# Interleaving the end of one attention tile and the beginning of a later one by separate shares

**Profiler page.** The page is one execution under the profiler, slowest core; times in us unless marked ns, Lnnn a source line. Parts: engine busy times, 40 slices in busy tenths (PEclk is TensorE's granted clock), DMA queues, the critical chain, the costliest instruction groups (busy, mean ns, idle before and its releaser), DMA issues. The chain is left out here.

```text
span 3048.3 us, 61910 instructions; the slowest of 8 cores (3033.3 to 3048.3 us)
## 1 busy us (share of the span) xinstructions
PE 2522.1 (83%) x20846; PEld 1799.1 (59%) x20960; DVE 1497.3 (49%) x3594; ACT 1312.5 (43%) x3148; POOL 385.0 (13%) x584
## 2 busy tenths in 40 slices
PE   3898998989887258888868888603999999999998
PEld 2666676766662035555545555403777767777776
DVE  1444443534441176665566654202656656655664
ACT  1443333434320034667625567402445545544543
POOL 1000000000002012121221221232000000000000
PEclk9999999999995568999979899956999999999999
DMA  9511112121109502112112121297001001100100
GB/s 169 99 34 54 47 36 64 34 66 34 53 20 191 124 1 70 59 50 67 54 50 78 43 67 54 62 134 103 29 29 57 29 29 43 43 29 33 53 29 29
DMA packets 188917, 178.79 MB, mean 59 GB/s; under 512 B 62369, under 2 KB 161441, under 8 KB 188608
## 3 DMA queue, kind: packets, MB, share of 16 engines
q1 hardware_dynamic: 109456, 136.95, 14.6%
q0 software_dynamic: 79152, 37.87, 10.8%
HBM read 156.00 MB, written 56.66 MB: 70 GB/s over the span
## 5 line engine op out<-in xcount | busy, mean ns | idle before, releaser
L1261 ACT ACTIVATE s_pe<-psf 128x512 bf16<-128x512 f32 x824 | 444.3, 605 | 302.0 <-PE psf L1195 188.5
L1544 PE MATMUL psf<-s_hTF,s_wup 128*128 128x256 bf16 x2816 | 365.7, 273 | 1.2 <-ACT s_hTF L1575 1.2
L1549 PE MATMUL psf<-s_hTF,s_wup 128*128 128x256 bf16 x2816 | 365.7, 273 | 0.0
L1557 PE MATMUL psf<-s_wdn,s_uT 128*128 128x512 bf16 x1361 | 306.3, 379 | 2.5
L1544 PEld LDWEIGHTS psf<-s_hTF,s_wup 128*128 128x128 bf16 x2816 | 275.3, 98 | 37.6 <-issue 1.7
L1549 PEld LDWEIGHTS psf<-s_hTF,s_wup 128*128 128x128 bf16 x2816 | 275.4, 98 | 32.8
L360 PE MATMUL psf<-s_wr,s_hTA 128*128 128x512 bf16 x992 | 229.5, 379 | 1.7
L1557 PEld LDWEIGHTS psf<-s_wdn,s_uT 128*128 128x128 bf16 x1408 | 136.2, 98 | 155.9
L1637 DVE SCALAR_TENSOR_TENSOR s_t<-psf,s_cw,s_t 128x256 f32<-128x256 f32 x352 | 169.2, 481 | 92.0 <-ACT s_t L1588 88.5
L1195 PE MATMUL psf<-s_QT,s_KST 128*128 128x512 bf16 (+1 forms) x544 | 207.5, 398 | 3.8 <-ACT s_pe L1261 1.3
L1595 ACT ACTIVATE s_ge<-s_t,s_cb 128x256 f32<-128x256 f32 x352 | 178.8, 508 | 53.4 <-DVE s_t L1638 52.6
(11 more groups left out here) (162 smaller groups left out, 4054.2 us busy)
## 6 DMA issues: line engine op xcount, KB each, us to landing
s_xt<-x SPq DMA_DIRECT2D x64, 512.0 KB, 6.1
x_scr<-s_xt SPq DMA_DIRECT2D x32, 512.0 KB, 2.8
s_xt<-x_scr SPq DMA_DIRECT2D x32, 512.0 KB, 5.5
out<-s_osb SPq DMA_DIRECT2D x32, 512.0 KB, 3.0
s_wup<-w_up POOLq DMA_DIRECT2D x44, 256.0 KB, 16.2
hT_scr<-s_hTA SPq DMA_DIRECT2D x16, 512.0 KB, 4.8
ma_scr<-s_maT SPq DMA_DIRECT2D x16, 512.0 KB, 3.6
s_hTB<-hT_scr SPq DMA_DIRECT2D x16, 512.0 KB, 4.0
```

The costliest lines, as they stand in the source:

```text
L1261: eng.activation(out=pe_[(p - 1) % 6][:], in_=scb[(p - 1) % 3][:, :], func=AF.Exp, scale=0.125).then_inc(s_exp, 1)
L1544: ins = eng.matmul(pa[:, 2:2 + TT], lhsT=wup[:, fc, 0, kc, :], rhs=hTs[t % 2][:, kc, :], start=(kc == 0), stop=(kc == 7))
L1549: ins = eng.matmul(pb[:, 0:TT], lhsT=wup[:, fc, 1, kc, :], rhs=hTs[t % 2][:, kc, :], start=(kc == 0), stop=(kc == 7))
L1557: ins = eng.matmul(pd[:, :], lhsT=uT[:, fc, sub * 128:(sub + 1) * 128], rhs=wdn[:, fc, half * 512:(half + 1) * 512], start=(fc == 0), stop ...
```

**Timings so far.**

| | before |
|---|---|
| median of 3 runs, us | 3057.59 (3054.2 to 3284.6) |
| profiled execution, us | 3049.8 |
| span of its slowest core, us | 3048.3 |
| granted TensorE clock, mean of that core | 0.910 |
| TensorE busy (PE) | 2522.1 us, 83% |
| VectorE busy (DVE) | 1497.3 us, 49% |
| ScalarE busy (ACT) | 1312.5 us, 43% |
| GpSimd busy (POOL) | 385.0 us, 13% |

**Computes.**

```python
s = jnp.einsum('bgrtd,bgcd->bgrtc', qh, kcmp) * scale
p_cmp = softmax(where(cmask, s - slopes * dcmp, NEG)) * cmask
o_cmp = jnp.einsum('bgrtc,bgcd->bgrtd', p_cmp, vcmp)
imp = jnp.einsum('bgrtc,cj->bgtj', p_cmp, overlap)
...
_, sel_idx = lax.top_k(imp, k_eff)
...
o_sel, o_win = lax.map(block_fn, jnp.arange(NQ))
...
o = gt[0] * o_cmp + gt[1] * o_sel + gt[2] * o_win
y_b = o @ w_nsa_o
merged = sigmoid(ga) * y_a + sigmoid(gb) * y_b
x = x + merged @ w_out
```

**Patch.**

`run` had two kinds of work: the pairs, and everything else in one list of streams. At each step it took a piece whose inputs are ready from the kind that had done the smaller share of its work, and within the second kind the beginning's streams stood before the end's. Now there are three kinds, pairs, beginning and end, each with its own share, and the ready piece of the kind with the smallest share is taken. Nothing else differs; the same instructions are issued in another order.

```diff
-        def run(main, streams):
-
-            total = [max(1e-9, sum(i[1] for i in main)), max(1e-9, sum(i[1] for s in streams for i in s))]
-            did = [0.0, 0.0]
-            main, streams = list(main), [list(s) for s in streams]
-            while main or any(streams):
+        def run(main, before, after):
+
+            kinds = [[list(main)], [list(s) for s in before], [list(s) for s in after]]
+            total = [max(1e-9, sum(i[1] for s in k for i in s)) for k in kinds]
+            did = [0.0, 0.0, 0.0]
+            while any(s for k in kinds for s in k):
                 now = free["PE"]
                 settle_others(now)
-                heads = []
-                if main:
-                    heads.append((0, main))
-                heads += [(1, s) for s in streams if s]
+                heads = [(w, s) for w, k in enumerate(kinds) for s in k if s]
...
                 if soon:
-                    first = 0 if did[0] / total[0] <= did[1] / total[1] else 1
-                    pick = ([x for x in soon if x[0] == first] or soon)[0]
+                    pick = min(soon, key=lambda x: did[x[0]] / total[x[0]])
...
-        run([], prologue(0))
+        run([], prologue(0), [])
...
-            streams = (prologue(n + 1) if n + 1 < NTL else []) + (epilogue(n - 1) if n else [])
-            run(pairs_of(n), streams)
-        run([], epilogue(NTL - 1))
+            run(pairs_of(n), prologue(n + 1) if n + 1 < NTL else [], epilogue(n - 1) if n else [])
+        run([], [], epilogue(NTL - 1))
```

**After the run.** The edit cost 0.66% of the run time.

The changed kernel is slower: 3077.77 us (median of 4 runs) against 3057.44 us for the kernel before in the same comparison, a ratio of 1.0066 with a 95% interval of 1.0043 to 1.0089. In some executions one die or both run at a lower granted clock and the time is 35 to 390 us longer; the ratios here, unlike the medians, leave such executions out. The kernel before took 3057 us on the chip of this comparison, 3047 us on that of the first experiments and 3045 us at best on that of the last two. So kernels are compared by their ratio to the kernel before, run on the same chip.

What follows compares the result with a forecast made beforehand. It took TensorE to bound the attention pass, except where a tile's beginning bunches up and TensorE waits for VectorE. The sum was 3057.6 - 21 - 10 + 12 = 3039 us, range 3008 to 3070.

Steps and rivals of the forecast that it cites:

- the waits on shared banks: Attention pass, where four selection chains run together: two thirds of 31.1 us of TensorE waits go, 21 us gained.
- squeezed into the first quarter of a tile: Premise on the kernel before: the beginning goes first and fills only the first quarter or so of each tile.
- the 702.8 us: Attention pass: the time it keeps TensorE busy, with some 120 us of its stretch idle.
- 0.8 us for each of 15 tile ends, 12 us back: Tile ends: the last selection's VectorE chain is left uncovered, an estimated loss of 12 us in sum.
- a rival with 3.3 us at every end: Tile ends each pay 3.3 us, 50 us; clock gains nothing; about 3086 us; given no chance of its own.
- 10 us from the clock: Attention pass: the granted clock drops less often, about 10 us gained.

Runs made afterwards that it cites:

- the first experiments: Four runs: changed kernel closing each tile's list early (0.992), beginning at twice the pace (1.0064), beginning lagging (1.03); kernel before closing early (3043.57 and 3045.06 us).
- the last two: Two runs on the changed kernel: beginning's share multiplied by 0.8 (0.9901); by 0.5, with each tile's list also closing early (1.0065).

**Why the prediction was wrong.**

It said 3039 us with a range of 3008 to 3070, and the kernel took 3077.8 us: 20.3 us slower than before, where 18 us faster were forecast.

**Main cause.** The time is lost at the close of each tile. The list of a tile is closed only when the last selection of the next tile's beginning is placed. With a share of its own the beginning ends exactly when pairs and end do, so nothing is left to cover the VectorE chain that the last transposes wait for. TensorE's waits in the last 10 us before the next tile's first score (the close) went from 39.9 to 90.5 us. With the close alone undone in the changed kernel (the rest of the beginning goes on beside the next tile's pairs) the time fell by about 45 us, to 0.992 of the kernel before. With the beginning's share counted at 0.8, so that its last selection transpose came at 93% of a tile (median) and not at 100%, it fell to 0.990 of it. Both keep beginning and end side by side. The same early close made in the kernel before, whose beginning is done at 58% of a tile, gained only 2 to 4 us.

**Right: the waits on shared banks.** It expected 21 of 31 us of four waits to go by spreading the beginning. Over the whole pass these four went from 33.9 to 7.9 us. Some such waits came up anew elsewhere (5.8 us of the gate projection for the copies of the queries), so the net figure is the fairer one: all waits outside the close fell from 112.6 to 77.4 us. One premise was off: the beginning was not squeezed into the first quarter of a tile, its last selection transpose came at 58% (median of 15 tiles). And the 702.8 us for which the pass was said to keep TensorE busy count from 1140 us on; over the whole pass it is 752 us.

**The step that failed: 0.8 us for each of 15 tile ends, 12 us back.** The mechanism was named, "nothing left to cover its VectorE chain", but the price was put at a quarter of the longest wait seen, without a row for it. The measured addition is 50.6 us, 3.4 us per tile end. The trace of the kernel before had the number, ahead of 1210 us, where the waits that the prediction used began: 21.2 of the pass's 22.7 us of transposes waiting for chosen blocks lie there. At the end of its first tile, which has 12 pairs and too little to cover four selections, stand these lines (VectorE, then TensorE; the core of the page before):

```profile
1097.90 0.14 DVE L1303 TENSOR_SCALAR s_rdc<-psf 128x4 f32<-128x4 f32 x1
...
1099.23 0.36 DVE L1308 TENSOR_REDUCE s_imp<-s_it 128x32 f32<-128x128 f32 x1
...
1100.46 0.18 DVE L1318 TENSOR_TENSOR s_imp<-s_imp,s_impA 128x32 f32<-128x32 f32 x1
...
1101.69 0.18 DVE L1322 TENSOR_SCALAR s_SELB<-s_imp 128x32 bf16<-128x32 f32 x1
```

```profile
1102.02 0.31 PE L1184 MATMUL psf<-s_ident,s_SELB 128*96 128x128 bf16 x1 [3.42 <-DVE s_SELB L1322]
...
1108.15 0.31 PE L1184 MATMUL psf<-s_ident,s_SELB 128*96 128x128 bf16 x1 [4.14 <-DVE s_SELB L1322]
```

One selection's chain takes VectorE 3.1 us: 1.7 us from the first small operation after the weighted sum to the summed importance and 1.4 us from there to the finished mask. TensorE stood idle up to 4.14 us for one transpose, and 11.4 us in sum ahead of that tile's four. In the changed kernel, at the close that starts at 1321.7 us, the ends of two chains with an eviction and a mask between left TensorE idle for 4.25 us of 5.0. The prediction had a rival with 3.3 us at every end and took it for the unlikely case; its price was right in the mean, which is partly luck, for the single ends went from 2 us less to 7 us more. Its time, 3086 us, was 8 us too long; the waits outside the close fell by 35 us and not by the 21 us that it took over.

**Not seen: 10 us from the clock.** The waits were moved, not ended, and they stand together. Summed over the clock records of the pass (median of all 8 cores), TensorE spent 165 us at the lower level before and 157 us after, and its busy time did not fall (752 and 756 us). With the close alone undone it spent 100 us there, with the share at 0.8 90 us, and its busy time for the same matmuls was 745 and 739 us. So a gain of this size was to be had, and the same close undid it. The rows show the two levels: right after the wait at 1326.4 us eight matmuls of 256 columns take 1.92 us, and eight of the same shape take 1.04 us at 1334.0 us. The Trainium skill, page "TensorE: Matmul & The Clock Gate", section "Wait — 56ns, not 53.3ns?", gives N ÷ 1.2 GHz from start to start when cold and N ÷ 2.4 GHz + 2.5 ns when warm; for 256 columns that is an estimate of 213 and 109 ns. By that rule the traces agree: 1.92 us less one matmul of 0.42 us is 214 ns for each of the seven steps, and 1.04 less 0.27 is 110 ns.

**Where my first explanation fell short.** With the close as the only cost, a beginning at twice the pace (its share counted at 0.5) should have gained. It took 1.0064 of the kernel before: the close came down to 43.1 us of waits, and the waits elsewhere rose to 120.1 us. So there are two costs that pull against each other. Spread to the very end, the chains are uncovered. At twice the pace the transposes wait for shared banks instead: 50.6 us for banks that hold another chain's weighted sum or the gated output projection, against 5.7 us in the changed kernel. In that kernel the four weighted sums of a tile stand within 10.9 us and not 15.8, in one stretch VectorE is busy 8.34 of 10 us, and half of the gated output projection falls between the transposes. Which of the two, the squeeze or the neighbour, costs how much was not tested. The waits, in us (in each kernel 9.7 us at the close stand ahead of the very first tile):

| share of the beginning counted at | last selection transpose at (median) | close | elsewhere | ratio to before |
|---|---|---|---|---|
| none of its own (before) | 58% | 39.9 | 112.6 | 1 |
| 0.5 | 71% | 43.1 | 120.1 | 1.0064 |
| 0.8 | 93% | 45.5 | 87.3 | 0.9901 |
| 1 (the change) | 100% | 90.5 | 77.4 | 1.0066 |
| 1.5 (lagging) | 100% | 144.0 | 93.9 | 1.03 (one run) |

In the median of all 8 cores the pass became 21.7 us longer, and waits are 16.0 of them. Another 4.2 us are busy time of TensorE, at the same matmuls; why is open.

**What to carry to other kernels.**

When work with a latency chain is spread evenly over a stretch that ends in a barrier, its last link lands on the barrier and is paid nearly in full: let it finish some microseconds early (here 4 to 10 us in half of the tiles, with a chain of 3.1 us), or let the rest run over into the next stretch. Then check what its pieces wait for, because finishing it much too early moved them onto shared banks here and cost as much. Price an uncovered chain at its whole length, from its rows, and not at a fraction.

**What the runs showed that was not expected.**

- A barrier in a list made ahead of time is paid like one on the chip. Nothing in the hardware made TensorE wait at the close: the next tile's first score needed neither of the last two selections, and it stood behind their transposes in the list. The Trainium skill, page "Perfetto Trace Analysis", section "Tensor Engine Instruction (MATMUL, LD_WEIGHTS)", says that ScalarE, VectorE and GpSimd take their instructions strictly first in, first out, and that TensorE reorders only to a small extent (weight loads ahead of matmuls). The traces agree: VectorE took the eviction at 1323.57 us and the mask before the chain that TensorE was waiting for, and at the close shown the next tile's score (1326.64 us) did not go past the waiting transpose (1326.44 us). In the kernel whose list closes without the rest of the beginning, the second transpose stands behind that score, and the score ran 0.2 us after the last weighted sum had begun.
- A factor of 0.8 on one share, with the same instructions in another order, moved the whole kernel by 1.65% (from 1.0066 to 0.9901). Of the some 50 us, 35 are waits (167.8 to 132.8 us), and TensorE's time at the lower clock level fell from 157 to 90 us with them.
